# A transformer layer on eight cores: a third residual tile in the last stage, squares in single steps, cast pieces placed by tile

### What is the reference?

```python
def swiglu(h, w_gate, w_up, w_down):
    return (jax.nn.silu(h @ w_gate) * (h @ w_up)) @ w_down
...
        x = x + 0.5 * swiglu(rms_norm(x, ffn1_norm[l]), ffn1_w_gate[l], ffn1_w_up[l], ffn1_w_down[l])
        h = rms_norm(x, mix_norm[l])
        proj = h @ w_in[l]
        ...
        y = jnp.concatenate([rms_norm(y_mla, out_norm_mla[l]), rms_norm(y_ssm, out_norm_ssm[l])], axis=-1)
        x = x + y @ w_o[l]
        x = x + memory_cross_attention(rms_norm(x, xattn_norm[l]), mem, mem_norm[l], ...)
        x = x + 0.5 * swiglu(rms_norm(x, ffn2_norm[l]), ffn2_w_gate[l], ffn2_w_up[l], ffn2_w_down[l])
```

### What does the change do?

- The tiles of stage D are laid out anew, and a third residual tile `xs_d[2]` takes the place of `krA`, `Qn_0` and `Qr_0`, which are dead by then. Pass m uses `xs_d[m % 3]`.
- The residual and the `ycat` load, one function before, are two: the residual of tile m is queued in pass m - 2 at piece 3 (tiles 2 and 3), `ycat` of tile m at the last piece of the pass before the one that uses it. Those of tile 1 are queued before pass 8.
- In stage A the eight squares of the next chunk are eight `bgB` steps, after tiles 13 to 20, and the sum of squares is the ninth, after tile 21. The input tile is loaded at piece 3, not 7.
- Three of six cast pieces a pass stay behind stores; three follow gate tiles 14, 16 and 18 of the next pass.
- `sp_q(1)` is queued ahead of the second half of the keys.

```diff
+    sp_kr = A.sp
     krA = A.alloc([128, T], BF16)
+    sp_Q0 = A.sp
+    Qn_0 = A.alloc([128, 4, 512], BF16)
+    Qr_0 = A.alloc([128, 4, 512], BF16)
     sp_R1 = A.sp
...
+    A.sp = sp_kr
+    xs_d.append(A.alloc([128, 8, 512], F32))
...
-        return xs_d[p % 2], hbf_d, actT_d, wgs_d, wus_d, wds_d, silt_d, ring_fd
+        return xs_d[(p - 8) % 3], hbf_d, actT_d, wgs_d, wus_d, wds_d, silt_d, ring_fd
...
-    PRE = [("xload", 0), ("fnorm", 0)] + [("fh", k) for k in range(4)]
+    PRE = [("fsq", k) for k in range(8)] + [("fnorm", 0)] + [("fh", k) for k in range(4)]
...
-            if bgB is not None and f >= NF - 2:
+            if bgB is not None and f >= NF - ahead:
                 step(bgB)
...
-        ffn_steps(tile, down, bg, bgB, nstep)
+        ffn_steps(tile, down, bg, bgB, nstep, 9 if p < 8 else 2)
...
-            if st == "fnorm":
+            if st == "fsq":
+                if i == 0:
+                    act.wait_ge(*dma("xs_a%d" % (c % 2)).ge(c))
+                act.activation(out=sq_a[:, i, :], in_=xs[:, i, :], func=AF.Square).then_inc(*act_made.inc("sq", "f", c))
+            elif st == "fnorm":
                 free = [dve_made.ge("h", c - 2, 7)] if c >= 2 else ([dve_made.ge("fh", 0, 7)] if c == 1 else [])
-                act_rms(act, ring_b, [(xs[:, k, :], 128) for k in range(8)], 512, D, sq_a, rstd_a,
-                        [dma("xs_a%d" % (c % 2)).ge(c)], free, "f", c)
+                act_root(act, ring_b, 512, D, rstd_a, free, "f", c)
...
-            if st in ("cqst", "krst", "ust", "knst", "vst", "rkst") and c < 7:
+            if st in ("cqst", "krst", "ust") and c < 7:
                 step(w2)
...
+            for f in (14, 16, 18) if c < 7 else ():
+                pool.wait_ge(*pe_made.ge("gate", c + 1, f))
+                step(w2)
...
-            if g == 7 and p < 7:
+            if g == 3 and p < 7:
                 sp_x(sp, p + 1)
-            if g == 2 and 8 <= p < 11:
-                sp_pre2(sp, p - 7)
+            if g == 3 and 8 <= p < 10:
+                sp_xs(sp, p - 6)
+            if g == NG - 1 and 8 <= p < 10:
+                sp_ycat(sp, p - 6)
...
+        sp_q(sp, 1)
         sp.wait_ge(*dve_made.ge("yall", 3, L - 1))
         sp_kv(sp, 1)
-        sp_q(sp, 1)
...
-        sp_pre2(sp, 0)
+        sp_xs(sp, 0)
+        sp_ycat(sp, 0)
         sp_ym(sp, 2)
         sp.wait_ge(*dma("w2").ge("all"))
         for g in range(3):
             sp_gu(sp, 8, g)
+        sp_ycat(sp, 1)
         sp_ym(sp, 3)
+        sp_xs(sp, 1)
         sp_ym(sp, 0)
...
-    def sp_pre2(sp, m):
+    def sp_xs(sp, m):
+
         own = slice(ORD[m] * 512, (ORD[m] + 1) * 512)
-        if m >= 2:
-            sp.wait_ge(*dma("out%d" % (m % 2)).ge(m - 2))
         if m == 0:
             sp.wait_ge(*dma("ysst").ge(3))
         elif m == 1:
             sp.wait_ge(*dve_made.ge("ymla", *HEADS[15]))
             sp.wait_ge(*pe_made.ge("pv", *UNITS[-1]))
-        sp.dma_start(out=xs_d[m % 2], in_=x1D[:, :, own]).then_inc(*dma("xs_d%d" % (m % 2)).inc(m))
+        elif m == 2:
+            sp.wait_ge(*dma("ymst").ge(ORD[3]))
+        else:
+            sp.wait_ge(*dma("out0").ge(0))
+        sp.dma_start(out=xs_d[m % 3], in_=x1D[:, :, own]).then_inc(*dma("xs_d%d" % (m % 3)).inc(m))
+
+    def sp_ycat(sp, m):
+        own = slice(ORD[m] * 512, (ORD[m] + 1) * 512)
         sp.wait_ge(*dma("ymst").ge(ORD[m]))
         sp.wait_ge(*dma("ysst").ge(ORD[m]))
         if m > 0:
```

More of the change, by code:

```diff
@@ L373, in build @@
     r2_c = A.alloc([128, 512], F32)
-    sp_Q0 = A.sp
-    Qn_0 = A.alloc([128, 4, 512], BF16)
-    Qr_0 = A.alloc([128, 4, 512], BF16)
+    sp_R1e = A.sp
     sp_R2 = A.sp
@@ L457, in build @@
     sq1 = [A.alloc([128, 1, 512], BF16), sq1b]
-    assert A.sp <= sp_Q0
+    assert A.sp <= sp_R1e
     A.sp = sp_R2
@@ L474, in build @@
     assert A.sp <= sp_G
+    A.sp = sp_kr
+    xs_d.append(A.alloc([128, 8, 512], F32))
+    assert A.sp <= sp_R1
     ring_f = Ring([0, 1, 2, 3])
@@ L579, in step, with ffn_steps @@
         return True
-    def ffn_steps(emit_f, emit_d, bg, bgB, nstep):
+    def ffn_steps(emit_f, emit_d, bg, bgB, nstep, ahead):
         more = bg is not None
@@ L1228, in act_p2 @@
             act.wait_ge(*dve_made.ge("x2", m, k))
-            act.activation(out=sq_d[:, k, :], in_=xs_d[m % 2][:, k, :], func=AF.Square).then_inc(*act_made.inc("sq", "xan", m))
+            act.activation(out=sq_d[:, k, :], in_=xs_d[m % 3][:, k, :], func=AF.Square).then_inc(*act_made.inc("sq", "xan", m))
         elif st == "xrs":
@@ L1263, in act_p2 @@
                 act.wait_ge(*dve_made.ge("x3", m, k))
-                act.activation(out=sq_d[:, k, :], in_=xs_d[m % 2][:, k, :], func=AF.Square).then_inc(*act_made.inc("sq", "f", 8 + m))
+                act.activation(out=sq_d[:, k, :], in_=xs_d[m % 3][:, k, :], func=AF.Square).then_inc(*act_made.inc("sq", "f", 8 + m))
         elif st == "f2rs":
@@ L1764, in dve_p2 @@
             m, d = a
-            xs = xs_d[m % 2]
+            xs = xs_d[m % 3]
             dve.wait_ge(*pe_made.ge("wo", m, d))
             if d == 0:
-                dve.wait_ge(*dma("xs_d%d" % (m % 2)).ge(m))
+                dve.wait_ge(*dma("xs_d%d" % (m % 3)).ge(m))
             dve.tensor_tensor(out=xs[:, d, :], in0=psum[ring.bank("wo", m, d)], in1=xs[:, d, :], op=ALU.add).then_inc(
@@ L1775, in dve_p2 @@
             for k in (2 * i, 2 * i + 1):
-                dve_scaled(dve, hbfx[:, k, :], xs_d[m % 2][:, k, :], cc["g_xa"][:, k:k + 1], rstd_d, "xh", m, k)
+                dve_scaled(dve, hbfx[:, k, :], xs_d[m % 3][:, k, :], cc["g_xa"][:, k:k + 1], rstd_d, "xh", m, k)
         elif st == "xqx":
@@ L1801, in dve_p2 @@
             for k in (2 * i, 2 * i + 1):
-                dve_scaled(dve, hbf_d[:, k, :], xs_d[m % 2][:, k, :], cc["g_ffn2"][:, k:k + 1], rstd_d, "fh", 8 + m, k)
+                dve_scaled(dve, hbf_d[:, k, :], xs_d[m % 3][:, k, :], cc["g_ffn2"][:, k:k + 1], rstd_d, "fh", 8 + m, k)
     def ymla_of(m):
@@ L1949, in pool_prog @@
             pool.wait_ge(*dve_made.ge("res", 8 + m, 7))
-            pool.dma_start(out=kp(outT)[:, :, ORD[m] * 512:(ORD[m] + 1) * 512], in_=xs_d[m % 2]).then_inc(*dma("out%d" % (m % 2)).inc(m))
+            pool.dma_start(out=kp(outT)[:, :, ORD[m] * 512:(ORD[m] + 1) * 512], in_=xs_d[m % 3]).then_inc(*dma("out%d" % (m % 2)).inc(m))
         pool.wait_ge(*dma("out0").ge(2))
```

### What does the profiler show before the change?

How to read it: one execution, slowest core, us unless ns; L and a number is a source line. 1 busy time by engine, 2 the same in 40 slices (tenths; PEclk the granted TensorE clock), 3 DMA queues, 4 the chain that set the end, 5 groups by cost and what they waited for, 6 DMA issues and landing times.

```text
span 2916.0 us, 35476 instructions; the slowest of 8 cores (2881.7 to 2916.0 us)
## 1 busy us (share of the span) xinstructions
PE 2329.2 (80%) x11828; PEld 1030.7 (35%) x11828; DVE 1072.6 (37%) x2259; ACT 1037.1 (36%) x1560; POOL 125.0 (4%) x156
## 2 busy tenths in 40 slices
PE   3637899979898898999955657878966878878998
PEld 1213334433343343443422433333332333323343
DVE  1676443334334332423238933332242222222221
ACT  2322232323323232333222036765742614515410
POOL 0000000000000000000000001020000000000000
PEclk9877789999999999999986778998988989989999
DMA  9986474544646464454536220022013152153162
GB/s 218 205 166 155 145 173 134 150 128 149 165 151 189 133 162 157 123 164 150 142 97 226 88 82 17 24 67 56 1 51 128 65 165 92 56 166 109 56 223 90
DMA packets 133438, 365.97 MB, mean 126 GB/s; under 512 B 36240, under 2 KB 50832, under 8 KB 129424
## 3 DMA queue, kind: packets, MB, share of 16 engines
q1 hardware_dynamic: 102608, 271.35, 28.7%
q0 software_dynamic: 27712, 76.62, 13.1%
q10 hardware_dynamic: 2944, 15.73, 1.5%
HBM read 341.32 MB, written 84.48 MB: 146 GB/s over the span
## 4 chain that ended last, share of the span: by engine, by line
PE 60%; DVE 14%; ACT 9%; DMA 8%; issue 7%; DVEq 1%; SPq 0%; ACTq 0%; POOL 0%; POOLq 0%
PE pb L616 33%; PE pb L644 16%; DMA arena<-WuB 4%; PE pb L610 2%; PE pb L900 2%; DVE arena L1299 2%; PE pb L901 2%; ACT arena L962 2%; PE pb L882 2%; PE pb L883 2%; DMA arena<-ysD 2%; ACT arena L985 1%; DMA arena<-xT 1%; DMA arena<-WgB 1%; ACT L970 1%
## 5 line engine op out<-in xcount | busy, mean ns | idle before, releaser
L616 PE MATMUL pb<-arena 128*128 128x512 bf16 (+1 forms) x5808 | 1384.9, 399 | 230.5 <-DMA arena<-ysD 66.3
L616 PEld LDWEIGHTS pb<-arena 128*128 128x128 bf16 (+1 forms) x5808 | 588.8, 103 | 997.0 <-issue 430.9
L644 PE MATMUL pb<-arena 128*128 128x512 bf16 x2112 | 486.3, 385 | 0.0
L1347 DVE TENSOR_TENSOR arena<-pb,arena 128x512 bf16<-128x512 f32 (+1 forms) x264 | 182.1, 691 | 734.9 <-PE pb L616 430.6
L985 ACT ACTIVATE arena<-pb 128x512 f32<-128x512 f32 (+1 forms) x264 | 156.2, 596 | 446.5 <-PE pb L616 340.2
L644 PEld LDWEIGHTS pb<-arena 128*128 128x128 bf16 x2112 | 201.6, 99 | 286.3 <-issue 82.0
L1276 ACT ACTIVATE arena<-pb,arena 128x512 bf16<-128x512 f32 (+3 forms) x320 | 189.1, 619 | 89.9 <-PE pb L883 80.7
L1352 DVE SCALAR_TENSOR_TENSOR arena<-pb,arena 128x512 f32<-128x512 f32 x96 | 66.4, 692 | 390.6 <-PE pb L644 389.6
L1299 DVE SCALAR_TENSOR_TENSOR arena<-arena 128x512 bf16<-128x512 f32 (+1 forms) x272 | 180.7, 713 | 76.7 <-ACT arena L973 74.9
L900 PE MATMUL pb<-arena 128*128 128x512 bf16 (+3 forms) x320 | 118.0, 369 | 108.3 <-DVE arena L1813 48.3
L985 ACT ACT_TABLE_LOAD x84 | 107.8, 1283 | 215.8 <-PE pb L616 213.7
(11 more groups left out here) (203 smaller groups left out, 1563.8 us busy)
## 6 DMA issues: line engine op xcount, KB each, us to landing
arena<-WdB SPq DMA_DIRECT2D x88, 704.0 KB, 5.4
arena<-WgB SPq DMA_DIRECT2D x110, 512.0 KB, 5.3
arena<-WuB SPq DMA_DIRECT2D x110, 512.0 KB, 6.6
arena<-xT SPq DMA_DIRECT2D x8, 2048.0 KB, 26.2
x1D<-arena POOLq DMA_DIRECT2D x8, 1024.0 KB, 9.1
arena<-x1D SPq DMA_DIRECT2D x4, 2048.0 KB, 11.7
outT<-arena POOLq DMA_DIRECT2D x4, 2048.0 KB, 7.5
arena<-ffn_wd POOLq DMA_DIRECT2D x8, 704.0 KB, 10.0
```

The costliest lines, as they stand in the source:

```text
L616: x = pe.matmul(out, lhsT=lhsT, rhs=rhs, start=i == 0, stop=i == n - 1)
L644: x = pe.matmul(po, lhsT=wds[0:fsz(f), s, f, :], rhs=actT[0:fsz(f), f, :], start=f == 0, stop=f == NF - 1)
L1347: dve.tensor_tensor(out=actT[0:fs, f, :], in0=psum[ring.bank("up", p, f)][0:fs, :], in1=silt[0:fs, f % 2, :], op=ALU.mult).then_inc(*dve_m ...
```

### How fast was the old version?

| what | value |
|---|---|
| three runs | 2951.13, 2913.37, 2930.24 us, median 2930.24 |
| profiled execution | 2917.57 us, span 2916.0 us on its slowest core, core 2 |
| spans of the cores | 2881.7 to 2916.0 us, granted clock 0.899 to 0.909 |
| busy, share of the span | PE 80%, DVE 37%, ACT 36%, POOL 4% |
| PE matmuls of the FFN, gate and up with the projections (L616), down (L644) | 1384.9 us, 486.3 us |
| input tile `xT`, 2048 KB | 8 loads, median 26.2 us from issue to landing |
| residual tile `x1D`, 2048 KB | 4 loads, median 11.7 us |
| `outT` store, 2048 KB | 4 stores, median 7.5 us |
| gate, up, down weight pieces | medians 5.3, 6.6 and 5.4 us |

### Faster or slower?

The kernel now needs 4.8% less time.

The changed kernel takes 2794.87 us (median of four runs, 2786.5 to 2796.64) against 2940.68 us; the ratio is 0.9519, with a 95% interval of 0.937 to 0.9669.

What follows compares the result with a forecast made beforehand. The prediction took PE as the limit in the last stage, with one hole a pass; 60 + 21 + 15 = 96 us, of which 82 kept: 2930 - 82 = 2848 us, range 2812 to 2890 in 8 of 10 cases.

Steps and rivals of the forecast that it cites:

- All three holes lie on the path: 60 us: Last stage: PE's three stands waiting for `ycat`, 59.9 us in all, would go; 60 us taken off.
- Stage A: 36 us forecast: Stage A, passes of FFN1: 21 us for the squares plus 15 us for PE's waits for gate and up weights.
- The squares: FFN1: squares as single steps fit ACT's idle time, ending PE's waits; seven passes at about 3 us, 21 us.
- The weights: Stage A: earlier input load and later cast pieces remove half of PE's waits for gate and up weights, 15 us.
- A part should come back: Whole kernel: of the 96 us summed only 82 kept, as waits that the removed ones hid should reappear.
- The rival: Stage A: input load ahead of slot 4's weights stops PE some 14 us in seven passes; about 2947 us; slower 0.03.

### Why the prediction fell short

The kernel went from 2940.68 to 2794.87 us (ratio 0.9519); the forecast was 2848 us from 2930, a gain of 82 us. By the two profiled executions the gain is 131 us, by the ratio 141 us. The main cause of the outcome is the one that was forecast first: passes 8 to 10 lost the hole of about 20 us that PE had at the start of each, where it waited for the `ycat` load, which was queued behind a residual load that waited for a store. The last-stage part of the change alone took 68 us out of these three passes, about half of the gain; the three changes of stage A alone took 50 us, and one moved query load alone 20 us. These sum to 138 us. The way from 82 to 138 us: 20 us for the query load that was left out, 8 us more in the last stage, 14 us more in stage A, and 14 us that were taken off for waits that come back and did not show in the total.

- **The step that failed: the query load was left out of the sum.** The prediction summed three parts of the change and put the fourth, the second query tile's load queued ahead of the second half of the keys, at nothing, without a reason. The trace of before had the wait, 20.3 us of VectorE for `pos_own` with 18.2 us of PE behind it, in a stage that was not looked at. Alone, this move measured 0.9922, and the attention fell from 476.0 to 455.9 us.
- **"All three holes lie on the path: 60 us" was right in mechanism and short in size.** The stage gained 68.4 us when changed alone. The holes measure 59.9 us; behind the hole PE also ran matmuls at a granted clock of 0.50, in the one looked at 27.2 us for 112 where 24.35 us suffice. In pass 9 of one core that is 19.5 + 2.9 of the 25.1 us gained; the rest is spread over the pass and was not assigned. With `ycat` queued early and still two residual tiles only 37 us came, and PE stopped for the residual add instead, so the early `ycat` alone does not do it; the third tile alone was not run.
- **Stage A: 36 us forecast, 50 measured.** The squares were sized at 21 us and gave 20.4 us of passes 1 to 7. The weights were sized at half of their waits, 15 us, for the input load and the moved cast pieces together. The input load alone did that, and passes 1 to 7 fell by 18.6 us. The pacing of the cast pieces removed the rest: the waits for weights by the median of the cores went from 24.3 us to 11.0 with the load alone, to 16.0 with load and squares and to 0.0 with all three, and the pacing step was 9.7 us of these passes. So this term measured 28 us instead of 15.
- **"A part should come back": 14 us were taken off for waits that reappear, and nothing was added for the clock.** The waits did come back: PE's waits on ACT's silu and VectorE's multiply grew from 10.1 to 21.0 us on core 2 and from 7.4 to 21.6 us in passes 1 to 7 on core 4. The term that was missing is the clock: on core 4 PE was busy for 1041.7 us before and 1023.4 us after with the same 4700 matmuls, 18 us that outweigh the waits.
- **The rival was wrong.** It was that the input load ahead of the weights of the next slot would stop PE 14 us a pass. Moved alone, it made the passes shorter.

The weights were late, and the SP timeline of before (core 2) shows what was under way in one pass:

```profile
734.33 0.38 SPq L2053 DMA_DIRECT2D arena<-xT  x1
740.28 0.32 SPq L2046 DMA_DIRECT2D arena<-WgB  x1
740.65 1.39 SPq L2047 DMA_DIRECT2D arena<-WuB  x1
742.14 0.90 SPq L2017 DMA_DIRECT2D arena<-WdB  x1
...
759.70 12.90 SPq L2047 DMA_DIRECT2D arena<-WuB  x1
```

The 2 MB of input (`xT`) went out just ahead of three weight loads, in the part of the pass where stores and cast pieces run too; the weights issued at 740.28 were what PE waited for until 765.04. That the input and the cast pieces are the cause is shown by moving them: the input alone took the waits from 24.3 to 11.0 us, the pacing of the pieces the last 16.0 us. The cast pieces go out from POOL and the weights from SP. The Trainium skill, DMA: Bandwidth & Descriptors, section "Issuing engines are not separate DMA queues", says that transfers of all issuing engines run on the same 16 DMA engines and interleave. The runs agree, since POOL's pieces, moved by a few tiles, took the last 16.0 us of waits for SP's loads away.

### What carries over to other kernels?

Read the waits of every stage that the diff touches, one-line moves included: here the smallest edit was worth 20 us. A stall of PE for 20 us cost more than its length, as the matmuls behind it ran slower (2.9 us here); size that part from the same matmuls at the lower and at the higher granted clock. A load that is late by its place in a queue and a buffer that comes free late are two causes in one stall; taking the first away gave half. Before comparing one core with itself in two traces, look at its granted clock in each stretch: a stretch at 0.81 in one of them would have been read as the effect of the change.

### What was not expected of the hardware?

- On cores 4 and 5 the last pass of the changed kernel took 139.0 and 137.8 us, on the other six 115.9 us, with the same work. PE was busy for 138.35 of these 139 us on core 4, at a mean granted clock of 0.82:

```profile
2636.00:2775.00 139.00, 138.35 (x526) 55.84 (x524) 20.78 (x31) 14.41 (x23) 0.89 (x1) 0.82 0.34 116
```

  The whole of it from 2643 us on is at 0.81, neither of the two levels. The level did not come with the change: in the kernel before, cores 0 to 3 show the same 0.81 between 255 and 417 us; core 2:

```profile
314.00:363.00 49.00, 45.48 (x172) 18.35 (x170) 17.68 (x31) 12.63 (x19) 0.88 (x1) 0.81 0.35 110
368.00:416.00 48.00, 48.00 (x184) 19.78 (x183) 19.71 (x35) 17.67 (x29) 4.94 (x8) 0.81 0.67 173
```

  In the changed kernel cores 0 and 1 had it in passes 0 and 1 (their pass 1 took 175.6 and 172.3 us, that of cores 2 to 7 158 to 160 us) and cores 6 and 7 in pass 0; the query load alone had it in the last pass of cores 4 and 5 (122.7 and 128.5 us), and with the input load alone, or with load and squares, no core had it. So it fell on two or four cores of a die, in one part of the program or another, while PE was mostly busy (45.48 of 49 us and 48.00 of 48 us in the rows above). Why was not tested. Without it the slowest core would have ended some 5 us sooner, as core 0 ended at 2779.7 us.
- A load that SP often issues in 0.3 to 0.4 us held its sequencer for 12.90 us while 2 MB of input and several weight loads were outstanding.
- With the weights' waits gone the cores came closer together: on the cores without a stretch at 0.81 there, passes 1 to 7 took 1131.5 to 1159.0 us before and 1090.2 to 1093.6 us after. The waits for weights had differed by core, 8.5 to 36.7 us.
